# A decoder layer on Trainium2: the delta stage with 32x32 inverted diagonal blocks and a re-written scan

## The chip, the cores and the metric

The kernel runs on one core of a Trainium2 chip. The metric is the device time of one execution in microseconds (us). A core has TensorE (PE; its weight loads are shown apart as PEld), VectorE (DVE), ScalarE (ACT), GpSimd (POOL) and SyncE (SP), which only issues DMAs here. The engines run their own instruction streams in order and meet through semaphores.

## What is computed

One layer: conditioning, a gated DeltaNet mixer, output projection with layer norm, expert routing, 32 experts, and a combine step. Only the mixer is touched. Per head and per chunk of tokens it needs (`C` is 64 in the reference; the kernel uses chunks of 128, which is the same recurrence):

```
lmat = einsum('bhnid,bhnjd->bhnij', kb, k) * decay * strict
amat = lmat + eye(C)
u = triangular_solve(amat, vb, unit_diagonal=True)
w = triangular_solve(amat, kb * exp(gc), unit_diagonal=True)
qk = einsum('bhnid,bhnjd->bhnij', q, k) * decay
# scan over chunks:
v_new = un - wn @ S
o = (qn * exp(gn)) @ S + qkn @ v_new
S = S * exp(g_last) + (kn * exp(g_last - gn)).T @ v_new
```

## The kernel before

The delta stage is `deltanet_phase`. It works on 32 items; an item is one of 8 heads in one of 4 quarters of the sequence. An item holds QT=4 tiles (chunks) of 128 tokens, so most of its arrays are 128x512. The state `S` of a head is 128x128.

The order of the work is written out by hand, one list for each engine (`item(i)` in each block). On PE an item consists of small 128x128 products and transposes, and of 96 large 128x512 products that project inputs of later items (`fill(n)` issues n of them). The large ones are spread as filling between the small ones: 6 (`FILL_Q`), 12 (`FILL_K`), then 5 and 4 around each level, 6 (`FILL_W`), and 5 and 4 in each of the four scan steps.

The triangular inverse of `amat` is built in four pieces of work:

- `scale_keys(i+1)` on DVE (line 1080 on) makes the column scales and `lower` (the masked gram `lmat` of item i+1), inside item i.
- `fetch_base(i+1)` on SP stores `lower` to HBM (line 683) and loads the 16x16 diagonal blocks as `base_l`, on 32 partitions (line 688). `invert_base(i+1)` on POOL (lines 769 to 786) inverts them by 14 steps of two dependent instructions, L775 and L779. `spread_base(i+1)` on SP stores the blocks (line 694) and loads them as `base_b` (line 697).
- `spread_inverse(i+1)` on DVE (line 1043) puts them on the diagonal of `inv`. It is the first DVE instruction of item i+1.
- Three levels on PE double the block size from 16 to 128. Each has products `lower x inv`, a transpose of `inv`, a mask on DVE (`merge`, line 1055), second products, and an addition on DVE (`update`, lines 1061 and 1064).

The scan then takes four steps. `k_beta x inv_t` gives `w`, negated into `w_neg` by ACT; a step computes `inv_t x v_beta + w_neg x S`, copies it (`v_new`), and updates `S`.

The convolutions of q, k and v are four DVE taps each. `act_k`, the active k, has one buffer, so the k of item i+1 is made (line 1036) at the start of item i. In items 0 to 5 the weights of item i+2 are also split in high and low parts, in four pieces: `split_high` on ACT (line 869), `split_low` on POOL (line 797). From item 6 on the split weights come back from HBM, 4 MB for an item.

Of the kernel before, what the change touches and what calls it, by code (L numbers as in the profile page):

```python
# [61 lines left out]
BASE = 16  # L62
NB = P // BASE
FIRST_LEVEL = 4
LEVELS = 3
ROW = BASE * QW + BASE


class Handed:

    def __init__(self, nc, ctx):
# [6 lines left out]
        self.base_mask = sb("base_mask", [P, P])  # L78
        self.state = sb("state", [P, H, P])
# [17 lines left out]
def conditioning_phase(nc, handed, c, x, ada_w, ada_b, w_in, conv_w, norm_g, a_log, dt_bias, hm_rows, cum_rows):  # L97

    with ExitStack() as ctx:
# [81 lines left out]
        def _(pool):  # L181
# [17 lines left out]
            done = 2  # L199
# [320 lines left out]
FILL_Q, FILL_K, FILL_MID, FILL_NEXT, FILL_W, FILL_V, FILL_S = 6, 12, 5, 4, 6, 5, 4  # L520


def deltanet_phase(nc, handed, hm_rows, cum_rows, w_split, low_rows, base_rows, w_in, ada_w, ada_b, mod_rows, mixed):

    with ExitStack() as ctx:
# [3 lines left out]
        ident, level_mask, base_mask, state, halo, halves, half_norm_g = (  # L529
            handed.ident, handed.level_mask, handed.base_mask, handed.state, handed.halo, handed.halves, handed.half_norm_g)  # L530
        conv_in = sb("conv_in", [P, 2, TAPS - 1 + QW])
        conv_acc = sb("conv_acc", [P, 2, QW])
        tanh = sb("tanh", [P, 2, QW])
        act_q, act_k, act_v = (sb(f"act_{n}", [P, QW]) for n in "qkv")
# [11 lines left out]
        prod = sb("prod", [P, QW])  # L546
        k_beta = [sb(f"k_beta{i}", [P, QW]) for i in range(2)]
# [3 lines left out]
        base_l = sb("base_l", [QT * NB, BASE, BASE])  # L551
        base_t = sb("base_t", [QT * NB, BASE, BASE])
        base_u = sb("base_u", [QT * NB, BASE * BASE // 4])
        base_b = sb("base_b", [P, QT, BASE])

        w_neg, v_new, o_norm, q_grown = expo, sq_k, v_beta, act_q
# [27 lines left out]
        def slots(name):  # L584
# [14 lines left out]
        k_beta_done, k_end_done, v_beta_done, attn_done, attn_masked, lower_done, inv_made = sems(  # L599
            "k_beta_done k_end_done v_beta_done attn_done attn_masked lower_done inv_made")  # L600
        base_step, base_made = sems("base_step base_made")
        level_p, level_pm, level_q, level_inv, level_tr, level_trc = (
            sems(f"{n}_a {n}_b") for n in "level_p level_pm level_q level_inv level_tr level_trc".split())
        w_mm, w_done, o_ready, o_sq, o_sum_done, o_c1, o_c2, o_c3, o_c4, o_c5, o_s_done, o_scaled, o_tr, o_done = sems(
            "w_mm w_done o_ready o_sq o_sum_done o_c1 o_c2 o_c3 o_c4 o_c5 o_s_done o_scaled o_tr o_done")
        scan_v, scan_vs, scan_s, scan_st = (sems(" ".join(f"{n}{t}" for t in range(QT))) for n in "scan_v scan_vs scan_s scan_st".split())
# [5 lines left out]
        ACC = (0, 1, 0)  # L612
# [26 lines left out]
        def _(sp):  # L639
# [39 lines left out]
            def fetch_base(i):  # L679

                sp.wait_ge(lower_done, i + 1)
                after(low_loaded, 16 * QT * i)
                sp.dma_start(low_rows[0:P * QW].rearrange("(p w) -> p w", p=P), lower[i % 2][:]).then_inc(low_stored, 16)
                sp.wait_ge(low_stored, 16 * (i + 1))
                after(base_made, i)
                blocks = low_rows.rearrange("(n m) -> n m", n=NB)[:, 0:BASE * QW].rearrange("n (c t r) -> n c t r", c=BASE, t=QT)
                for t in range(QT):
                    sp.dma_start(base_l[t * NB:(t + 1) * NB], blocks[:, :, t, 0:BASE]).then_inc(low_loaded, 16)

            def spread_base(i):  # L690

                sp.wait_ge(base_made, i + 1)
                after(base_loaded, 16 * i)
                sp.dma_start(base_rows.rearrange("(q m) -> q m", q=QT * NB), base_t[:].rearrange("q r c -> q (r c)")).then_inc(base_stored, 16)
                sp.wait_ge(base_stored, 16 * (i + 1))
                after(inv_made, i)
                sp.dma_start(base_b[:], base_rows.rearrange("(t n r c) -> (n r) t c", t=QT, n=NB, r=BASE)).then_inc(base_loaded, 16)
# [15 lines left out]
            fetch_base(0)  # L713
            load_cum(1)
            spread_base(0)
            for i in range(ITEMS):
# [11 lines left out]
                if i + 1 < ITEMS:  # L728
                    fetch_base(i + 1)
# [27 lines left out]
        def _(pool):  # L757
# [1826 lines left out]
```

## Time and profile before

| | us |
|---|---|
| median of 3 runs | 2889.87 (2888.67 to 2893.59) |
| the profiled execution | 2891.48, span 2889.8 |
| delta stage | about 120 to 1525 of the span |
| busy share of the span: PE, DVE, ACT, POOL | 84%, 62%, 36%, 44% |

The profile is of one execution. What lies outside its span is 1.7 us. A busy share is a mean over stages with different limits; the stage in question is read by its own rows. The granted clock is TensorE's, as a share of full speed (1.00 is 2.4 GHz, 0.50 is 1.2 GHz). A timeline row can merge several instructions; the number behind the x says how many.

### The profile page before, as it was taken

The page shows a single profiled execution, that of the slowest core. Times are in us where ns is not written, and L with a number is a line of the kernel's source. Part 1 is how long each engine was busy: PE and PEld are TensorE (multiplying, and loading weights), DVE is VectorE, ACT ScalarE, POOL GpSimd, SP SyncE. Part 2 cuts the span into 40 slices and gives each one's busy share as a digit, 9 for nine tenths or more (in the row PEclk, how much of TensorE's full clock was granted, in tenths as well). Part 3 has the DMA queues.
Part 4 walks back from the last instruction along what each step waited for, and adds up shares of the span by engine and source line. Part 5 has one row for each costly group of instructions (what it writes and reads, how often), then busy time and mean ns, then how long its engine had stood idle before and what let it go on. Part 6 is the DMA issues. An engine that isn't in the chain of part 4 may idle for free. (4 is left out here: it accounts for less than half of the span.)

```text
span 2889.8 us, 43917 instructions
## 1 busy us (share of the span) xinstructions
PE 2430.8 (84%) x13430; PEld 2031.7 (70%) x13431; DVE 1781.7 (62%) x2899; ACT 1052.4 (36%) x1865; POOL 1268.6 (44%) x1785
## 2 busy tenths in 40 slices
PE   6567879999999999999996995299999999999800
PEld 3456767877888787888865885288888888888700
DVE  1456666666667666666665776564466856466357
ACT  3323232333233323332321111264466746465222
POOL 1365544443434344334423554252356644355166
PEclk9789999999999999999998997599999999999955
DMA  8533444433243323352345442494689977688575
GB/s 340 209 105 117 164 133 154 155 137 137 89 161 135 139 84 138 135 198 96 126 188 179 147 145 103 160 364 176 239 307 382 345 293 277 251 323 312 209 272 208
DMA packets 250820, 566.06 MB, mean 196 GB/s; under 512 B 54956, under 2 KB 105396, under 8 KB 241332
## 3 DMA queue, kind: packets, MB, share of 16 engines
q1 hardware_dynamic: 226900, 480.25, 45.6%
q0 software_dynamic: 11808, 43.00, 4.4%
q10 hardware_dynamic: 11968, 41.03, 3.5%
q8 instruction: 74, 1.21, 0.2%
q14 instruction: 70, 0.57, 0.1%
HBM read 446.32 MB, written 117.88 MB: 195 GB/s over the span
## 5 line engine op out<-in xcount | busy, mean ns | idle before, releaser
L1251 PE MATMUL handed_pa<-handed_hm,handed_w_hi 128*128 128x512 f32 x2016 | 661.8, 410 | 2.3 <-ACT delta_conv_in L893 2.3
L2107 POOL TENSOR_TENSOR expert_down_lo<-expert_raw,expert_down_hi 128x1024 fp32r<-128x1024 f32 x128 | 329.1, 2602 | 203.2 <-ACT expert_down_hi L2143 203.2
L1251 PE MATMUL handed_pa<-handed_hm,handed_w_lo 128*128 128x512 f32 x1008 | 417.6, 414 | 0.0
L1251 PEld LDWEIGHTS handed_pa<-handed_hm,handed_w_hi 128*128 128x128 f32 x2016 | 361.4, 192 | 56.0 <-ACT delta_conv_in L893 3.0
L2200 DVE TENSOR_TENSOR expert_up_lo<-expert_raw,expert_up_hi 128x1024 fp32r<-128x1024 f32 x256 | 328.6, 1353 | 13.9 <-ACT expert_up_hi L2143 13.1
L908 ACT ACTIVATE delta_tanh<-delta_conv_acc 128x512 f32<-128x512 f32 x96 | 60.6, 631 | 591.2 <-DVE delta_conv_acc L1018 591.2
L1018 DVE SCALAR_TENSOR_TENSOR delta_conv_acc<-delta_conv_in,handed_conv_all,delta_conv_acc 128x512 f32<-128x512 f32 x288 | 263.7, 916 | 4.6
L2143 ACT CAST expert_up_hi<-expert_raw 128x1024 fp32r<-128x1024 f32 x256 | 246.9, 1063 | 53.1 <-DMA expert_raw<-in_w_up 53.1
L1251 PEld LDWEIGHTS handed_pa<-handed_hm,handed_w_lo 128*128 128x128 f32 x1008 | 191.4, 190 | 34.3
L1279 PE MATMUL delta_b<-delta_inv,delta_lower 128*128 128x128 f32 x768 | 124.9, 287 | 59.5 <-ACT delta_k_end L921 54.8
L2295 PE MATMUL expert_p_gate<-expert_up_hi,expert_x_hi 128*128 128x512 f32 x384 | 155.6, 405 | 13.2 <-DVE expert_x_lo L2206 10.0
L1279 PEld LDWEIGHTS delta_b<-delta_inv,delta_lower 128*128 128x128 f32 x768 | 109.5, 198 | 79.4 <-issue 67.6
L817 POOL TENSOR_TENSOR delta_root<-delta_norm_sq,handed_halves 128x8 f32<-128x8 f32 (+1 forms) x33 | 53.5, 1621 | 238.7 <-DVE delta_norm_sq L1168 227.8
L2212 DVE TENSOR_TENSOR expert_hid<-expert_p_upp,expert_gate_s 128x512 f32<-128x512 f32 x48 | 33.2, 692 | 196.3 <-ACT expert_gate_s L2153 196.3
L775 POOL TENSOR_TENSOR delta_base_u<-delta_base_l,delta_base_t 32x14 f32<-32x14 f32 (+6 forms) x448 | 137.3, 306 | 35.3
L779 POOL TENSOR_TENSOR delta_base_t<-delta_base_t,delta_base_u 32x14 f32<-32x14 f32 (+6 forms) x448 | 136.8, 305 | 35.1
L2295 PE MATMUL expert_p_upp<-expert_up_hi,expert_x_lo 128*128 128x512 f32 x384 | 150.9, 393 | 0.0
L2295 PE MATMUL expert_p_gate<-expert_up_lo,expert_x_hi 128*128 128x512 f32 x384 | 150.4, 392 | 0.0
L2295 PE MATMUL expert_p_upp<-expert_up_hi,expert_x_hi 128*128 128x512 f32 x384 | 150.4, 392 | 0.0
L2295 PE MATMUL expert_p_gate<-expert_up_hi,expert_x_lo 128*128 128x512 f32 x384 | 150.2, 391 | 0.0
L2295 PE MATMUL expert_p_upp<-expert_up_lo,expert_x_hi 128*128 128x512 f32 x384 | 150.2, 391 | 0.0
L839 POOL TENSOR_TENSOR delta_o_s<-delta_o_s,delta_o_sum 128x4 f32<-128x4 f32 x32 | 16.1, 502 | 289.8 <-DVE delta_o_sum L1195 289.8
(346 smaller groups left out, 5567.4 us busy)
## 6 DMA issues: line engine op xcount, KB each, us to landing
expert_raw<-in_w_gate SPq DMA_DIRECT2D x128, 512.0 KB, 7.1
expert_raw<-in_w_up SPq DMA_DIRECT2D x128, 512.0 KB, 8.4
expert_raw<-in_w_down SPq DMA_DIRECT2D x64, 1024.0 KB, 9.0
handed_w_hi<-w_split SPq DMA_DIRECT2D x24, 2048.0 KB, 7.8
handed_w_lo<-w_split SPq DMA_DIRECT2D x24, 2048.0 KB, 12.6
y_rows<-expert_y_out ACTq DMA_DIRECT2D x50, 512.0 KB, 6.5
handed_w_raw<-in_w_in SPq DMA_DIRECT2D x128, 128.0 KB, 2.6
w_split<-handed_w_hi SPq DMA_DIRECT2D x8, 2048.0 KB, 6.5
```

The lines of the kernel that those rows point to most:

```text
L775: nc.gpsimd.tensor_tensor(new, base_l[:, j, j + 1:].unsqueeze(2).to_broadcast([QT * NB, rows, cols]), base_t[:, j:j + 1, 0:cols].to_broadc ...
L779: nc.gpsimd.tensor_tensor(base_t[:, j + 1:, 0:cols], base_t[:, j + 1:, 0:cols], new, ALU.subtract).then_inc(base_step, 1)
L817: nc.gpsimd.tensor_tensor(root[i % 2][:, s], norm_sq[:, s], halves[:, s], ALU.pow).then_inc(root_done, 1)
L908: nc.scalar.activation(tanh[:, TANH[c], :], src, ACT.Tanh, scale=0.5).then_inc(tanh_done[c], 1)
L1018: nc.vector.scalar_tensor_tensor(conv_acc[:, a, :], conv_in[:, a, j:j + QW], w, conv_acc[:, a, :], ALU.mult, ALU.add).then_inc(tap[j][c], 1)
L1251: last = nc.tensor.matmul(bank_of(c, i)[:], w[i % 2][:, k, c, :], hm[:, (i // KT) % 2, (0, 1, 0)[part], k, :], start=(n == 0), stop=(n == ...
L1279: last = nc.tensor.matmul(one(out, t), one(lhs, t), one(rhs, t), start=True, stop=True)
L2107: nc.gpsimd.tensor_tensor(lo, raw[i][:, j, :], hi.bitcast(F32), ALU.subtract).then_inc(lo_made[i], 1)
L2143: nc.scalar.copy(hi, raw[i][:, j, :]).then_inc(hi_made[i], 1)
L2200: nc.vector.tensor_tensor(lo, raw[i][:, j, :], hi.bitcast(F32), ALU.subtract).then_inc(lo_made[i], 1)
L2212: nc.vector.tensor_tensor(hid[:], p_upp[:], gate_s[:], ALU.mult).then_inc(hid_done, 1)
L2295: last = nc.tensor.matmul(p[:], a[:, k, :], w[:, k, n * DE:(n + 1) * DE], start=(k == 0 and s == 0), stop=(k == KT - 1 and s == 2))
```

## The change

- The diagonal blocks are 32x32 instead of 16x16 (`BASE`), 16 blocks for an item. Each block stands on 8 partitions; every partition holds the whole block (`base_l`) and makes 4 of its 32 columns (`OWN`), on all 128 partitions. `invert_base` becomes 31 steps of two dependent instructions on 128 x (4 x 31) down to 128 x (4 x 1) elements. The two masks behind them are gone; a copy of a stored identity stands ahead of them.
- `LEVELS` is 2 instead of 3. The spread blocks arrive transposed in `inv_t`; four more PE transposes and one ACT copy (`turn_base`) make `inv`. Only the last level transposes `inv`.
- The store and load of `lower` move from SP to ACT (`store_lower`, four DMAs of 32 x 4 x 32 elements; `load_lower`, one DMA of 128 x 4 KB).
- `w` is not made. A scan step multiplies the state by k itself (`scan_k`), DVE forms `v_beta` scaled from it (`carried_values`), PE multiplies by `inv_t`, DVE negates. `k_beta` and `w_neg` are gone.
- k has two buffers, and the k of item i+2 is made at the end of item i.
- The first tap of each convolution moves from DVE to ACT. `split_low` of pieces 0 and 1 moves from POOL to DVE; POOL does `roots(i)` behind `invert_base(i+1)`.
- `spread_inverse(i)` stands behind the masked gram `attn` and ahead of `scale_keys(i+1)` on DVE.

```
-BASE = 16
+BASE = 32
-FIRST_LEVEL = 4
-LEVELS = 3
+FIRST_LEVEL = 5
+LEVELS = 2
+BLOCKS = QT * NB
+GROUPS = P // BLOCKS
+OWN = BASE // GROUPS
...
-FILL_Q, FILL_K, FILL_MID, FILL_NEXT, FILL_W, FILL_V, FILL_S = 6, 12, 5, 4, 6, 5, 4
+FILL_Q, FILL_K, FILL_BASE, FILL_MID, FILL_NEXT, FILL_V, FILL_O, FILL_CARRY, FILL_NEW, FILL_STATE = 6, 4, 8, 5, 4, 3, 4, 3, 4, 4
...
+                nc.gpsimd.tensor_scalar(base_t[:], base_eye[:], 1.0, 1.0, ALU.mult, ALU.mult).then_inc(base_step, 1)
+                pool.wait_ge(low_loaded, 16 * (i + 1))
+                for k in range(BASE - 1):
+                    cols = BASE - 1 - k
+                    new = base_u[:, 0:OWN * cols].rearrange("q (c r) -> q c r", r=cols)
...
+                    nc.gpsimd.tensor_tensor(new, base_l[:, k, k + 1:].unsqueeze(1).to_broadcast([P, OWN, cols]),
+                                            base_t[:, :, k:k + 1].to_broadcast([P, OWN, cols]), ALU.mult).then_inc(base_step, 1)
...
+                    last = nc.gpsimd.tensor_tensor(base_t[:, :, k + 1:], base_t[:, :, k + 1:], new, ALU.subtract)
...
+            def load_lower(i):
+                act.wait_ge(low_stored, 16 * NB * (i + 1))
+                after(base_made, i)
+                act.dma_start(base_l[:].rearrange("p c r -> p (c r)"),
+                              low_rows.rearrange("(q m) -> q m", q=BLOCKS).unsqueeze(1).to_broadcast([BLOCKS, GROUPS, BASE * BASE])
+                              ).then_inc(low_loaded, 16)
...
+                    nc.tensor.matmul(one(b5, t), one(act_k[i % 2], t), S(i), start=True, stop=True).then_inc(scan_k[t], 1)
+                    if t == 0:
+                        pe.wait_ge(q_grown_done, V)
                     nc.tensor.matmul(one(b3, t), one(q_grown, t), S(i), start=True, stop=False)
-                    fill(FILL_V)
+                    fill(FILL_CARRY)
+                    pe.wait_ge(scan_u[t], V)
+                    nc.tensor.matmul(one(b0, t), one(inv_t, t), one(v_beta, t), start=True, stop=True).then_inc(scan_v[t], 1)
+                    fill(FILL_NEW)
```

**DVE at the start of an item.** Before, from `spread_inverse` (L1043) to `lower` (L1077):

```order
L1043 TENSOR_TENSOR delta_inv<-delta_base_b,handed_base_mask 128x512
L1036 SCALAR_TENSOR_TENSOR delta_act_k<-delta_tanh,delta_conv_acc 128x512
L1072 TENSOR_SCALAR delta_expo<-delta_cum_row,handed_scal_all 128x128 x4
L1077 SCALAR_TENSOR_TENSOR delta_attn<-delta_b,delta_col_s,delta_decay 128x128 x4
L1121 TENSOR_TENSOR delta_v_beta<-delta_b,delta_o_s 128x512
L1084 TENSOR_REDUCE delta_sums<-delta_sq_k 128x4
```

Now, the same place (L1040 is `spread_inverse`, the last row is `lower` of the next item):

```order
L1069 TENSOR_SCALAR delta_expo<-delta_cum_row,handed_scal_all 128x128 x4
L1074 SCALAR_TENSOR_TENSOR delta_attn<-delta_b,delta_col_s,delta_decay 128x128 x4
L1040 TENSOR_TENSOR delta_inv_t<-delta_base_b,handed_base_mask 128x512
L1081 TENSOR_REDUCE delta_sums<-delta_sq_k 128x4
L1084 TENSOR_SCALAR delta_norm_sq<-delta_sums 128x4
L1086 RECIPROCAL delta_inv_sq<-delta_norm_sq 128x4
L1090 TENSOR_TENSOR delta_col_s<-delta_inv_sq,handed_scal_all 128x4
L1093 TENSOR_TENSOR delta_kend_s<-delta_col_s,handed_scal_all 128x4
L1074 SCALAR_TENSOR_TENSOR delta_lower<-delta_b,delta_col_s,delta_decay 128x128 x4
```

The silu of k has left this place, and `lower` of item i+1 still stands behind the spread inverse of item i.

**ACT in the first half of an item (i of 6 or more).** Before:

```order
L947 ACTIVATE delta_sq_q<-delta_b 128x512
L928 ACTIVATE delta_sq_k<-delta_b 128x512
L931 ACTIVATE delta_decay<-delta_expo 128x512
L921 ACTIVATE delta_k_beta<-delta_b,handed_scal_all 128x128 x4
L921 ACTIVATE delta_k_end<-delta_b,delta_kend_s 128x128 x4
L908 ACTIVATE delta_tanh<-handed_pa 128x512
L917 ACTIVATE delta_inv_t<-delta_b 128x256 x2
```

Now (L898 is `turn_base`, L904 `take_transpose` at the last level, L892 the tanh of v, L911 and L916 the store and load of `lower`):

```order
L949 ACTIVATE delta_sq_q<-delta_b 128x512
L892 ACTIVATE delta_tanh<-handed_pa 128x512
L929 ACTIVATE delta_decay<-delta_expo 128x512
L932 ACTIVATE delta_sq_k<-delta_b 128x512
L898 ACTIVATE delta_inv<-delta_b 128x512
L922 ACTIVATE delta_k_end<-delta_b,delta_kend_s 128x128 x4
L911 DMA low_rows<-delta_lower 32x4x32 x4
L904 ACTIVATE delta_inv_t<-delta_b 128x256 x2
L892 ACTIVATE delta_tanh<-delta_conv_acc 128x512
L916 DMA delta_base_l<-low_rows 128x1x1024
```

The load of the blocks, which stood on SP behind its own store alone, is now behind `take_transpose` and the tanh of v on ACT.

**SP in an item.** Now:

```order
L677 DMA handed_w_hi<-w_split 128x4096
L677 DMA handed_w_lo<-w_split 128x4096
L687 DMA delta_cum_row<-cum_rows 128x512
L700 DMA mixed<-delta_o_out 128x512
L693 DMA base_rows<-delta_base_t 128x128
L696 DMA delta_base_b<-base_rows 128x4x32
```

Two issues of the chain are left on SP, those behind the inversion (L693 and L696); the next item's weights stand behind them.

## Rows read from the trace of the kernel before

**Rows 1.** Windows: us, busy us of PE, PEld, DVE, ACT, POOL, clock, DMA share, GB/s.

```profile
466.30:1492.00 1025.70, 961.21 (x5926) 828.49 (x5924) 679.87 (x1519) 323.20 (x838) 413.57 (x991) 1.00 0.35 132
```

**Rows 2.** POOL's timeline (start us, us, instruction): mask of `attn` in items 1, 6, 31.

```profile
209.78 0.64 POOL L822 TENSOR_SCALAR_AFFINE_SELECT delta_attn<-delta_attn 128x512 f32<-128x512 f32 x1 [4.13 <-DVE delta_attn L1077]
...
466.27 0.64 POOL L822 TENSOR_SCALAR_AFFINE_SELECT delta_attn<-delta_attn 128x512 f32<-128x512 f32 x1 [4.13 <-DVE delta_attn L1077]
...
1492.05 0.64 POOL L822 TENSOR_SCALAR_AFFINE_SELECT delta_attn<-delta_attn 128x512 f32<-128x512 f32 x1 [1.50 <-DVE delta_attn L1077]
```

**Rows 3.** PE's timeline, start of item 19; in brackets idle time before, and who ended it.

```profile
1003.83 0.66 PE L1284 MATMUL delta_b<-handed_ident,delta_act_k 128*128 128x128 f32 x4 [1.78 <-DVE delta_act_k L1036]
1004.32 1.06 PE L1274 MATMUL delta_b<-delta_act_k 128*128 128x128 f32 x8
1005.13 0.71 PE L1251 MATMUL handed_pa<-handed_hm,handed_w_hi 128*128 128x512 f32 x2
...
1007.27 0.62 PE L1251 MATMUL handed_pa<-handed_hm,handed_w_hi 128*128 128x512 f32 x2
...
1009.16 0.68 PE L1279 MATMUL delta_b<-delta_inv,delta_lower 128*128 128x128 f32 x4 [1.05 <-ACT delta_k_end L921]
```

**Rows 4.** POOL's timeline in the first inversion, with DVE idle.

```profile
145.46 0.20 POOL L775 TENSOR_TENSOR delta_base_u<-delta_base_l,delta_base_t 32x14 f32<-32x14 f32 x1
...
149.34 0.27 POOL L775 TENSOR_TENSOR delta_base_u<-delta_base_l,delta_base_t 32x56 f32<-32x56 f32 x1
149.69 0.28 POOL L779 TENSOR_TENSOR delta_base_t<-delta_base_t,delta_base_u 32x56 f32<-32x56 f32 x1
```

**Rows 5.** POOL's timeline in item 19: a 128x512 subtraction, and the inversion for item 20.

```profile
1000.49 1.29 POOL L805 TENSOR_TENSOR handed_hm<-handed_hm 128x512 fp32r<-128x512 f32 x1
...
1016.00 0.61 POOL L769 TENSOR_SCALAR delta_base_t<-delta_base_l 32x256 f32<-32x256 f32 x1 [0.80 <-DMA delta_base_l<-low_rows]
...
1018.37 0.72 POOL L775 TENSOR_TENSOR delta_base_u<-delta_base_l,delta_base_t 32x36 f32<-32x36 f32 x1
...
1028.43 0.50 POOL L786 TENSOR_SCALAR_AFFINE_SELECT delta_base_t<-delta_base_t 32x256 f32<-32x256 f32 x1
```

**Rows 6.** DVE's timeline, items 19 and 20.

```profile
1006.35 0.68 DVE L1084 TENSOR_REDUCE delta_sums<-delta_sq_k 128x4 f32<-128x512 f32 x1
...
1007.88 1.12 DVE L1077 SCALAR_TENSOR_TENSOR delta_lower<-delta_b,delta_col_s,delta_decay 128x128 f32<-128x128 f32 x4
...
1017.46 1.53 DVE L1018 SCALAR_TENSOR_TENSOR delta_conv_acc<-delta_conv_in,handed_conv_all,delta_conv_acc 128x512 f32<-128x512 f32 x2
...
1043.71 0.68 DVE L1043 TENSOR_TENSOR delta_inv<-delta_base_b,handed_base_mask 128x512 f32<-128x512 f32 x1
```

**Rows 7.** SP's timeline: the load of `base_b`, in items 3 and 19.

```profile
348.96 0.37 SPq L697 DMA_DIRECT2D delta_base_b<-base_rows  x1
...
1031.30 0.37 SPq L697 DMA_DIRECT2D delta_base_b<-base_rows  x1
```

**Rows 8.** DMA issues of 1000 to 1045: queue, count, KB each, median us to landing.

```profile
delta_cum_row<-cum_rows SPq DMA_DIRECT2D x1, 256.0 KB, 3.0
...
delta_base_b<-base_rows SPq DMA_DIRECT2D x1, 32.0 KB, 1.8
```

**Rows 9.** DMA issues of 1740 to 1900, and of 262 to 467.

```profile
expert_gate<-mod_rows SPq DMA_DIRECT2D x1, 512.0 KB, 4.2
...
handed_w_raw<-in_w_in SPq DMA_DIRECT2D x56, 128.0 KB, 2.6
```

**Rows 10.** Windows around a stop of PE in item 3 (columns of rows 1).

```profile
319.00:322.00 3.00, 0.50 (x2) 0.54 (x3) 2.20 (x8) 1.62 (x5) 0.55 (x1) 0.52 0.87 228
...
325.00:328.00 3.00, 3.00 (x17) 2.54 (x16) 1.80 (x6) 1.39 (x3) 0.03 (x1) 0.85 0.12 11
```

**Rows 11.** ACT's and POOL's timelines in item 4: the split of weight pieces 0 and 1.

```profile
363.77 1.06 ACT L869 ACTIVATE handed_w_hi<-handed_w_raw 128x1024 fp32r<-128x1024 f32 x1 [1.58 <-DMA handed_w_raw<-in_w_in]
...
365.19 4.69 POOL L797 TENSOR_TENSOR handed_w_lo<-handed_w_raw,handed_w_hi 128x1024 fp32r<-128x1024 f32 x2
```

More of the change, by code:

```diff
@@ L198, in _ @@
             nc.gpsimd.memset(handed.base_mask[:], 1.0).then_inc(masks, 1)
-            done = 2
+            nc.gpsimd.memset(handed.base_eye[:], 0.0).then_inc(masks, 1)
+            done = 3
+            for m in range(BLOCKS):
+                pool.wait_ge(masks, done)
+                nc.gpsimd.affine_select(out=handed.base_eye[:], in_=handed.base_eye[:], compare_op=ALU.not_equal, fill=1.0,
+                                        base=BASE * m, pattern=[[-1, OWN], [1, BASE]], channel_multiplier=-OWN).then_inc(masks, 1)
+                done += 1
             block_of = handed.base_mask[:].rearrange("p (n c) -> p n c", n=NB)
@@ L1184, in item @@
                 for t in range(QT):
-                    new_values(i, t)
-                    if more:
-                        convolve(i + 1, Q_SLOT, t)
+                    carried_values(i, t)
+                    if more and t < 2:
+                        convolve(i + 1, Q_SLOT, 1 + 2 * t)
+                    if ahead and t == 3:
+                        convolve(i + 2, K_SLOT, 1)
+                    if t == 2:
+                        dve.wait_ge(sq_q_done, V)
+                        nc.vector.tensor_reduce(sums[:, 0], tiles(sq_q), AX.X, ALU.add).then_inc(sum_q_done, 1)
@@ new lines, in item @@
+                    new_values(i, t)
+                    if t == 2:
+                        dve.wait_ge(sum_q_done, V)
+                        dve.wait_ge(root_done, V)
+                        nc.vector.tensor_scalar(norm_sq[:, 0], sums[:, 0], 0.25, 1e-6, ALU.mult, ALU.add).then_inc(norm_q_done, 1)
+                    if more and t == 0:
+                        convolve(i + 1, Q_SLOT, 2)
+                    if i > 0 and t == 1:
+                        gate_output(i - 1)
+                    if ahead and t == 3:
+                        convolve(i + 2, K_SLOT, 2)
@@ L1203, in item @@
                     add_bias(5)
[L1204 to L1208 removed]
+            for j in range(1, TAPS):
                 convolve(0, K_SLOT, j)
@@ L1324, in item @@
                 fill(FILL_K)
+                pe.wait_ge(inv_made, V)
+                after(scan_st[QT - 1], V - 1)
+                transposes(b1, inv_t).then_inc(base_tr, 1)
+                fill(FILL_BASE)
                 for l in range(LEVELS):
```

299 lines of the change are left out of this document (130 added, 169 removed).

## The prediction

> **What bounds the kernel now.** I read the windows first: from item 6 to item 31 PE is busy 961 of 1025.7 us at clock 1.00 [rows 1]. The starts of the `attn` masks give the period of an item: (1492.05 - 466.27)/25 = 41.0 us for items 6 to 31, and (466.27 - 209.78)/5 = 51.3 us for items 1 to 6, in which the weights are split [rows 2]. PE's timeline then shows where the steady item loses time: 1.78 us until `act_k` is there and 1.05 us until `k_end` is there, 2.8 us in all [rows 3]. So the steady item is bound by PE's own work, 38.2 us of it.
>
> A second cycle runs beside it, and the reader should find it, because the change works on it: `lower` of item i+1, its store, its load, POOL's inversion, store, load, `spread_inverse(i+1)`, and behind that on DVE `lower` of item i+2. Before, `lower` ends at 1009.0, the inversion runs from 1016.00 to 1028.93 (12.9 us), `base_b` is issued at 1031.30 and landed at 1033.1; DVE spreads it only at 1043.71, with no idle time before it [rows 5 to 8]. The cycle has 10.6 us to spare.
>
> **What PE gains.** Four transposes take 0.49 us; eight issues, which are four 128x128 products, take 0.81 us to the next start; nine large products take 1007.27 - 1005.13 = 2.14 us, 0.24 us each [rows 3]. The third level had 8 products and 4 transposes, the 4 products of `w` go, and a scan step has five products before and after. With 8 transposes of levels gone and 4 of the base added, an item loses 12 products (2.4 us) and 4 transposes (0.5 us). The second k buffer takes away the 1.78 us. The other wait may stay. PE would need 41.0 - 2.9 - 1.8 = 36.3 us for an item, 35.3 if the other wait went too. DVE loses first taps, a level and four halves of masks, and wins `carried_values`; at 680 of 1025.7 us busy [rows 1] it is no bound in a steady item. The first taps, three ACT operations of 0.6 us, lie in ACT's idle time.
>
> **The inversion.** 62 dependent instructions replace 28 and three larger ones. Alone, an instruction takes 0.20 us at 14 elements and 0.27 to 0.28 at 56, and the next one starts 0.08 us after its end (149.34 + 0.27 to 149.69) [rows 4]. A 128x512 subtraction takes 1.29 us [rows 5]. On 128 partitions with 4 x c elements, c from 31 to 1, I take 0.182 us + 1.67 ns an element up to 56, and from there the line from 0.275 at 56 to 1.29 at 512, which is 2.23 ns an element. For one kind: 14 sizes up to 56 make 3.25 us, 17 above it make 17 x 0.275 + 612 x 0.00223 = 6.04 us. Twice 9.3 is 18.6, and 62 gaps of 0.08 are 5.0: 23.6 us alone. If the cost stopped growing at 56 elements, it would be 22 us. This price carries the forecast; no row has 124 elements on 128 partitions, so both ends go into the range. The Trainium skill (GPSIMD Engine Reference, "Elementwise — side-by-side cycle accounting") speaks against the change: GpSimd needs about 2.6 cycles an element with two inputs and VectorE is the engine for such work. An estimate by that page is 3968 elements x 2.17 ns = 8.6 us above the fixed parts, where my two slopes give 7.3; the period would be 1.3 us longer.
>
> Beside DVE it is longer: at 1018.37 an instruction of 36 elements takes 0.72 us, against some 0.24 by the line above, while DVE runs taps with two SBUF inputs (1017.46, two in 1.53 us) [rows 5, 6]. Some 0.45 us are lost for each such DVE instruction. Behind the load stand eight of them (three taps each of q and k, two silus): 3.6 us. That makes 27.2 us; with none lost 23.6, with twelve at 0.5 us 29.6. The Trainium skill (SBUF — State Buffer, "SBUF: two separate sides") says that such a DVE operation and a GpSimd operation hold a shared port pair exclusively, for the whole instruction. By that rule up to 0.74 us are lost each, 5.9 us instead of 3.6; the row above lies between nothing and that.
>
> **The new cycle, from the end of `spread_inverse(i)` as 0.** DVE has `kend` 1.5 us later (1006.35 to 1007.88) and `lower` 1.1 us after that [rows 6], at 2.6. ACT makes `k_end` in 1.1 us, ready at 2.8, then issues the four stores, 0.37 us each as SP's issue takes [rows 7], until 4.3. PE transposes the base (0.5 us), fills 8 (1.9), waits for `k_end` until 2.8, four products 0.8, fill 5 1.2, second products 0.8, fill 4 1.0, products and transposes of the last level 1.3: 7.9 us. ACT copies the last half (0.4), then the tanh of v (0.6), with the latencies between them 9.2 us. Only then is `load_lower(i+1)` issued; the store has had 4.9 us. Before, store and load took 7.0 us together (1009.0 to 1016.00) [rows 5, 6], so 4.9 us are about what the store needs, and I add nothing for it. Was the load issued right behind the store, this place would be 7 us instead of 9.
>
> In this cycle PE stands idle before the base, and the clock follows such a stop: in the window from 319 PE is busy for the last 0.5 us only and the clock is 0.52; in the window from 325 it is 0.85 again, so it came back near 325.9, 4.4 us after the work did [rows 10]. Some 4.5 us of work run at half speed: what was done by 2.8 is done by 4.7. The load's issue moves to 11.1 us.
>
> The load of 512 KB: 4.2 us, as `expert_gate` of the same 128 x 4 KB; 3.0 us at least, as `cum_row` of half the size [rows 8, 9]. Inversion 27.2. From its end to the issue of `base_b` 2.4 us (1028.93 to 1031.30), landing 1.8 [rows 5, 7, 8]. Spread 0.7 and 0.1 latency. The cycle is 11.1 + 4.2 + 27.2 + 4.2 + 0.8 = 47.5 us.
>
> That is more than the 36.3 us of PE and more than the 41.0 before. PE then waits 11 us of every item for the inverse; the saved products and the k buffer lie in that wait and bring nothing. 25 items from 6 on: 25 x (47.5 - 41.0) = +162 us.
>
> **Items with splits (0 to 5).** `base_b` is issued 2.6 us before 0. Behind it on SP stand the stores of 4 MB of split weights and the loads of the next pieces; the split of piece 0 starts 14.8 us after that issue (348.96 to 363.77) [rows 7, 11], at 12.2. `split_high` takes 1.1; `split_low` on DVE, twice the elements of the 0.68 us spread [rows 6], 1.4, and it stands ahead of the masks of level 0. They end at 15.4. Second products and two additions: 16.9; taps 2 and 3 of v: 18.4; `split_low` of piece 1: 19.8. The last piece is loaded behind that (four issues some 2.2 us, landing 2.6 [rows 9]), 24.6; high and low parts on ACT and POOL 1.1 and 2.4 (4.69 for two [rows 11]), with latencies 28.3. POOL's inversion is behind it: 28.3 + 27.2 + 4.2 + 0.8 = 60.5. Against 51.3 that is 9.2 us in each of six items, +55 us. If the pieces arrived early and the blocks' load alone decided, it would be some 20 us in all.
>
> At the end, the last item's PE work is 3 to 5 us shorter: -4. The identities made on POOL (16 masks of 128x128) lie in its wait for ACT in the conditioning stage.
>
> **Sum.** 2891.5 + 162 + 55 - 4 = 3104 us by the profiled execution; the median lies 1.6 lower, 3103.
>
> **Rivals.**
> *PE stays the bound (faster).* The cycle would have to be under 41 us. With an inversion of 22 us, a load of 3.0 us and PE's clock kept at 1.00 (9.2 instead of 11.1) it is 9.2 + 3.0 + 22 + 4.2 + 0.8 = 39.2: -1.8 us in 25 items, +20 in the first six, about 2865 us. To reach PE's own 36.3 us the inversion had to take 19 us, 0.23 us an instruction without a gap lengthened; that would give -118 and some 2790. For it: the instruction price is extrapolated. Against: three terms have to lie at their low ends at once.
> *The cycle lies lower but above 41 us (slower).* One of the terms small, as 43 to 45 us: 2950 to 3040.
> *A longer cycle (much slower).* Weights of 4 MB are in flight in the first 10 us, so the store and load take 2 us more, and the port costs 6 us: 52 us, +275, +70 in the first items, 3230. The point from which any of these decide is where the chain passes 41 us; 6.5 us more than that are forecast.
>
> **Chances.** The forecast cycle, 45 to 50 us: 0.60. The lower one above 41: 0.17. The longer one: 0.11. Faster: 0.09. Within 0.2% (6 us, about what this kernel's measurement can tell from no change): 0.03. The range for 8 in 10 reaches from the lower cycle to the edge of the longer one, 2950 to 3190.
>
> **What the changed profile would show.** `spread_inverse` (L1040) with idle time ended by the DMA of `base_b`, in every item; PE idle some 10 us before the base's transposes; its clock at half there; the inversion at 27 us; the masks of `attn` 47 us apart from item 6 on and 60 before. If L1040 has no idle time and PE is busy throughout, the forecast is wrong; if the inversion is under 22 us, its instruction price is the wrong term.

## The result and the profile after

| | us, median | range of the runs | ratio to before, 95% interval |
|---|---|---|---|
| before | 2890.08 | 2888.67 to 2893.59 | |
| changed | 3143.82 | 3140.58 to 3145.25 | 1.0874 [1.0856, 1.0893] |

The kernel became 8.7% slower. The forecast of 3103 us had the side and most of the size: +213 us forecast, +254 measured. The profiled execution spans 3143.6 us, and 2889.8 before. By the `attn` masks of items 0, 6 and 31, which stand at 176.42, 540.78 and 1746.13 now, and at 162.57, 466.27 and 1492.05 before, the difference of the spans divides into +13.9 us ahead of item 0, +60.7 in items 0 to 6, +179.6 in items 6 to 31 and -0.3 behind them.

The mask has moved within the item, though. In the last item it stood 3.6 us behind the spread inverse and stands 0.7 behind it now; in item 0 it stood 3.4 us behind and stands 1.1 ahead. So the outer terms are better read from the spreads themselves (177.54, 538.85 and 1745.43 now; 159.14, 462.61 and 1488.42 before): +18.4, +57.8, +180.8 and -3.2. The last spread, before and now:

```profile
1488.42 0.68 DVE L1043 TENSOR_TENSOR delta_inv<-delta_base_b,handed_base_mask 128x512 f32<-128x512 f32 x1
```

```profile
1745.43 0.69 DVE L1040 TENSOR_TENSOR delta_inv_t<-delta_base_b,handed_base_mask 128x512 f32<-128x512 f32 x1 [10.05 <-DMA delta_base_b<-base_rows]
```

The page of the changed kernel, its busy times and granted clock, then its costliest groups (line, engine, operands, shapes, count | busy us, mean ns | idle time before, releaser):

```profile
PE 2397.5 (76%) x12534; PEld 1995.3 (63%) x12535; DVE 1721.2 (55%) x2815; ACT 1040.4 (33%) x1705; POOL 1583.3 (50%) x2811
...
PEclk8777887889889889889888799859999999999955
...
L771 POOL TENSOR_TENSOR delta_base_u<-delta_base_l,delta_base_t 128x124 f32<-128x124 f32 (+30 forms) x992 | 340.4, 343 | 496.1 <-DMA delta_base_l<-low_rows 420.1
...
L775 POOL TENSOR_TENSOR delta_base_t<-delta_base_t,delta_base_u 128x124 f32<-128x124 f32 (+30 forms) x992 | 348.7, 352 | 77.7
...
L1297 PE MATMUL delta_b<-handed_ident,delta_inv_t 128*128 128x128 f32 x128 | 35.7, 434 | 339.8 <-DVE delta_inv_t L1040 339.8
L1040 DVE TENSOR_TENSOR delta_inv_t<-delta_base_b,handed_base_mask 128x512 f32<-128x512 f32 x32 | 22.2, 692 | 391.3 <-DMA delta_base_b<-base_rows 391.3
```

The windows view of items 6 to 31, to be held against [rows 1]:

```profile
540.78:1746.13 1205.35, 929.17 (x5214) 794.89 (x5213) 648.26 (x1443) 311.21 (x709) 679.72 (x1792) 0.88 0.34 123
```

PE was busy 961 of 1025.7 us; now it is busy 929 of 1205, and for about as long as it was idle before the base's transposes (339.8 us in 32 items, 10.6 each) the reader finds `spread_inverse` waiting for `base_b` (391.3 us, 12.2 each). The mean clock of the stretch went from 1.00 to 0.88. DVE, which had no idle time ahead of the spread [rows 6], waits there in every item.

One turn of the cycle, from the changed kernel's timeline (start us, us, instruction, [idle before <- releaser]):

```profile
1078.48 0.69 DVE L1040 TENSOR_TENSOR delta_inv_t<-delta_base_b,handed_base_mask 128x512 f32<-128x512 f32 x1 [11.56 <-DMA delta_base_b<-base_rows]
...
1081.31 1.13 DVE L1074 SCALAR_TENSOR_TENSOR delta_lower<-delta_b,delta_col_s,delta_decay 128x128 f32<-128x128 f32 x4
...
1082.47 1.84 ACTq L911 DMA_DIRECT2D low_rows<-delta_lower  x4
...
1089.78 0.62 ACT L892 ACTIVATE delta_tanh<-delta_conv_acc 128x512 f32<-128x512 f32 x1
...
1090.83 0.55 ACTq L916 DMA_DIRECT2D delta_base_l<-low_rows  x1
...
1095.23 0.40 POOL L771 TENSOR_TENSOR delta_base_u<-delta_base_l,delta_base_t 128x124 f32<-128x124 f32 x1 [13.90 <-DMA delta_base_l<-low_rows]
...
1122.16 0.32 SPq L693 DMA_DIRECT2D base_rows<-delta_base_t  x1
...
1123.69 0.37 SPq L696 DMA_DIRECT2D delta_base_b<-base_rows  x1
...
1125.76 0.69 DVE L1040 TENSOR_TENSOR delta_inv_t<-delta_base_b,handed_base_mask 128x512 f32<-128x512 f32 x1 [11.60 <-DMA delta_base_b<-base_rows]
```

The transfers issued from 1078 to 1125 (KB each, us from issue to landing; the two rows of weights are those issued at 1124, and the ones beside this item's stores took 8.1 and 12.5):

```profile
handed_w_hi<-w_split SPq DMA_DIRECT2D x1, 2048.0 KB, 7.8
handed_w_lo<-w_split SPq DMA_DIRECT2D x1, 2048.0 KB, 12.8
delta_base_l<-low_rows ACTq DMA_DIRECT2D x1, 512.0 KB, 4.3
...
low_rows<-delta_lower ACTq DMA_DIRECT2D x4, 16.0 KB, 6.9
```

Counted from the end of the spread at 1079.17:

| term | forecast | measured |
|---|---|---|
| issue of `load_lower` | 11.1 | 1090.83 - 1079.17 = 11.7 |
| load, to the first product on POOL | 4.2 | 1095.23 - 1090.83 = 4.4 |
| inversion, to the issue of its store | 27.2 | 1122.16 - 1095.23 = 26.9 |
| its way back, to the start of the spread | 4.2 | 3.6 |
| spread | 0.8 | 0.7 |
| cycle | 47.5 | 47.3 |

The clock in this item (windows: us, busy us of PE, clock, DMA share, GB/s):

```profile
1078.00:1081.00 3.00, 1.77 (x6) 0.50 1.00 324
1081.00:1084.00 3.00, 3.00 (x10) 0.50 1.03 431
1084.00:1087.00 3.00, 3.00 (x21) 0.89 1.03 438
1087.00:1090.00 3.00, 3.00 (x22) 1.00 0.63 228
1117.00:1120.00 3.00, 0.00 (x0) 0.80 0.00 0
```

The clock falls in the wait (0.80 in the last row) and is at 0.50, the 1.2 GHz level, until about 1084.7; PE had done nothing for 9.8 us before 1079.23. The DMA column shows what the forecast's sum left out: from 1078 to 1087 the DMA engines are full.

### The profile page after: what moved, and what is told of

It is laid out like the page before. It is cut to its first block and busy times, and to the rows that moved or that the text cites. A ratio compares the mean times of both kernels' runs of the same rounds, so it can differ in the third digit from the quotient of the medians.

```text
span 3143.6 us, 42574 instructions
## 1 busy us (share of the span) xinstructions
PE 2397.5 (76%) x12534; PEld 1995.3 (63%) x12535; DVE 1721.2 (55%) x2815; ACT 1040.4 (33%) x1705; POOL 1583.3 (50%) x2811
## 5 line engine op out<-in xcount | busy, mean ns | idle before, releaser
L1264 PE MATMUL handed_pa<-handed_hm,handed_w_hi 128*128 128x512 f32 x2016 | 740.1, 435 | 53.0 <-ACT delta_conv_in L875 30.4
L771 POOL TENSOR_TENSOR delta_base_u<-delta_base_l,delta_base_t 128x124 f32<-128x124 f32 (+30 forms) x992 | 340.4, 343 | 496.1 <-DMA delta_base_l<-low_rows 420.1
L1264 PEld LDWEIGHTS handed_pa<-handed_hm,handed_w_hi 128*128 128x128 f32 x2016 | 386.2, 203 | 111.8 <-issue 29.7
L1264 PE MATMUL handed_pa<-handed_hm,handed_w_lo 128*128 128x512 f32 x1008 | 437.5, 434 | 0.0
L775 POOL TENSOR_TENSOR delta_base_t<-delta_base_t,delta_base_u 128x124 f32<-128x124 f32 (+30 forms) x992 | 348.7, 352 | 77.7
L2213 DVE TENSOR_TENSOR expert_up_lo<-expert_raw,expert_up_hi 128x1024 fp32r<-128x1024 f32 x256 | 328.0, 1351 | 13.0 <-ACT expert_up_hi L2156 12.1
L1297 PE MATMUL delta_b<-handed_ident,delta_inv_t 128*128 128x128 f32 x128 | 35.7, 434 | 339.8 <-DVE delta_inv_t L1040 339.8
L1297 PEld LDWEIGHTS delta_b<-handed_ident,delta_inv_t 128*128 128x128 f32 x128 | 22.9, 217 | 353.4 <-DVE delta_inv_t L1040 353.4
L1006 DVE SCALAR_TENSOR_TENSOR delta_conv_acc<-delta_conv_in,handed_conv_all,delta_conv_acc 128x512 f32<-128x512 f32 x288 | 226.1, 785 | 30.2 <-ACT delta_conv_acc L879 28.9
L1040 DVE TENSOR_TENSOR delta_inv_t<-delta_base_b,handed_base_mask 128x512 f32<-128x512 f32 x32 | 22.2, 692 | 391.3 <-DMA delta_base_b<-base_rows 391.3
L2308 PE MATMUL expert_p_gate<-expert_up_hi,expert_x_hi 128*128 128x512 f32 x384 | 155.5, 405 | 12.2 <-DVE expert_x_lo L2219 9.6
L898 ACT ACTIVATE delta_inv<-delta_b 128x512 f32<-128x512 f32 x32 | 19.1, 597 | 413.0 <-PE delta_b L1297 413.0
L2109 POOL COPY expert_index<-expert_table 128x1 int32 (+1 forms) x50 | 25.1, 503 | 222.0 <-PE expert_p_x L2269 219.4
## 6 DMA issues: line engine op xcount, KB each, us to landing
handed_w_lo<-w_split SPq DMA_DIRECT2D x24, 2048.0 KB, 12.5
```

The costliest lines, as they stand in the source:

```text
L771: nc.gpsimd.tensor_tensor(new, base_l[:, k, k + 1:].unsqueeze(1).to_broadcast([P, OWN, cols]), base_t[:, :, k:k + 1].to_broadcast([P, OWN, ...
L775: last = nc.gpsimd.tensor_tensor(base_t[:, :, k + 1:], base_t[:, :, k + 1:], new, ALU.subtract)
L1006: nc.vector.scalar_tensor_tensor(conv_acc[:, a, :], conv_in[:, IN[c], j:j + QW], conv_all[:, i % H, c, j:j + 1], conv_acc[:, a, :], ALU.mu ...
L1040: nc.vector.tensor_tensor(inv_t[:].rearrange("p (t n c) -> p t n c", t=QT, n=NB), base_b[:].unsqueeze(2).to_broadcast([P, QT, NB, BASE]), ...
L1264: last = nc.tensor.matmul(bank_of(c, i)[:], w[i % 2][:, k, c, :], hm[:, (i // KT) % 2, (0, 1, 0)[part], k, :], start=(n == 0), stop=(n == ...
L1297: last = nc.tensor.transpose(one(out, t), one(src, t), ident[:])
```

## The experiments

Every ratio is to the kernel before, run on the same chip. "Period" is the distance of the `attn` masks; the usual period is the median of 21 of the 25 items from 6 on, without the four long ones that the next section names (46.8 us in the changed kernel; their mean is 47.0).

**Five steps fewer** (`e1_steps26`), the last steps of the inversion left out, so that the inverse is incomplete:

```diff
-            steps = 2 * (BASE - 1)
+            STEPS = 26
+            steps = 2 * STEPS
...
-                for k in range(BASE - 1):
+                for k in range(STEPS):
```

> The changed kernel with the last 5 of the 31 steps of each inversion left out (the 10 smallest GpSimd instructions, so the inverse is incomplete; nothing else changes). Theory C, the cycle of lower, store, load, inversion, store, load, spread inverse sets the period of an item: ten instructions of 0.19 to 0.21 us and ten gaps of 0.08 are 2.8 us, with their share of the port losses up to 3.3, and they come off each of 31 periods one to one: -87 to -102 us, about 3050 us, period 44.2 us from item 9 on. Theory W, PE's work and its waits for DVE and ACT set the period and the idle time before the base's transposes only shows where PE happens to wait: no change, 3144.

Measured 3051.93 us, ratio 1.0557 [1.0527, 1.0588]; the usual period is 44.0 us. Ten instructions of about 0.21 us with gaps of 0.08, 2.9 us, were taken from the inversion, and the mean period of items 6 to 31 fell by 3.0 us (48.2 to 45.2). The cycle decides.

**Sixteen steps fewer** (`e2_steps15`): the same edit with 15.

> The changed kernel with the last 16 of the 31 steps of each inversion left out (32 GpSimd instructions; the inverse is incomplete). Theory C: 32 instructions are 10.2 us by the fitted price, 12 with their port losses; the cycle falls from 47.2 to some 35 us and PE's own work takes over, which the forecast put at 36.3 us. So the period is 36 to 37 us from item 9 on, 49 in items 1 to 5, and the time some 2790 us. Theory W: no change. If the period followed the cycle all the way, it would be 35.

Measured 2788.84 us, ratio 0.9647 [0.9606, 0.9688]. The usual period is 36.2 us, and PE is busy 708 of 740 us:

```profile
640.00:1380.00 740.00, 708.43 (x4145) 606.65 (x4144) 512.96 (x1157) 250.32 (x569) 376.72 (x792) 0.99 0.43 155
```

Once the cycle is out of the way, PE's own work sets the item, and it is what the prediction gave it, 36.3 us. (The period is the evidence here, not the whole time: behind the first product of the experts this run is 14 us shorter than the changed kernel, 1006.1 us against 1020.1, presumably since the incomplete inverse routes tokens otherwise.)

**PE kept warm** (`e3_warm`): 44 identity products ahead of PE's wait for the base; their result is not used.

```diff
                 transposes(b1, inv_t).then_inc(base_tr, 1)
...
+                for n in range(44):
+                    nc.tensor.matmul(one(b1, n % QT), ident[:], ident[:], start=True, stop=True)
                 pe.wait_ge(inv_made, V)
```

> The changed kernel with 44 products of the identity by itself issued on PE before it waits for the base (9.5 us in the 9.9 us in which it is idle; their result is overwritten). It keeps TensorE's clock up. Theory K, the path of the cycle to the load's issue goes through PE at half clock: the load is issued 1.9 us earlier, -48 us or more over 25 periods, 3096 us. Theory S, the store of the blocks, which lands only near the load's issue, is as late as PE's path: the clock is back at 1.00 and the load is issued at most 0.4 us earlier, -10 us, 3134 us.

Measured 3144.12 us, ratio 1.0876 [1.0845, 1.0908], no change; the clock is 0.99 from 700 to 1400, and the usual period still 46.7 us. The load's issue in one item:
```profile
1079.82 0.69 DVE L1040 TENSOR_TENSOR delta_inv_t<-delta_base_b,handed_base_mask 128x512 f32<-128x512 f32 x1 [11.97 <-DMA delta_base_b<-base_rows]
...
1089.83 0.62 ACT L892 ACTIVATE delta_tanh<-delta_conv_acc 128x512 f32<-128x512 f32 x1
...
1091.77 0.55 ACTq L916 DMA_DIRECT2D delta_base_l<-low_rows  x1
```

The tanh of v ends 9.9 us behind the spread instead of 11.2 (1090.45 - 1080.51, and 1090.40 - 1079.17 above), but the load is issued 11.3 us behind it instead of 11.7. What ACT waited for in items 6 to 31, of the changed kernel and then of this one (us in total, times, longest us):

```profile
ACT delta_inv_t L904 <- PE delta_b L1358: 160.4, 50, 7.0
...
ACT delta_conv_in L873 <- DMA low_rows<-delta_lower: 66.8, 23, 11.2
```

```profile
ACT delta_inv_t L904 <- PE delta_b L1360: 137.8, 50, 7.1
...
ACT delta_conv_in L873 <- DMA low_rows<-delta_lower: 94.4, 24, 12.5
```

The 22.6 us that ACT no longer waits for PE it waits for the blocks' store instead (+27.6). The half clock is real, but the load that it would delay is not allowed before the store has landed.

**Twelve large products out of each item** (`e4_lean`): of the projections of v and k, the inner `w_lo` products are left out.

```diff
+                    if i >= 1 and part == 2 and c in (V_SLOT, K_SLOT) and 1 <= k < KT - 1:
+                        continue
```

> The changed kernel with 12 of the 96 large products of each item left out (part of the low-order terms of k and v; the result is less exact). PE does 2.7 us less per item. Theory C: PE only waits longer for the inverse, the time changes by less than 6 us: 3144. Theory W: -2.7 us in 31 periods, -84 us, 3060 us.

Measured 3133.08 us, ratio 1.0838 [1.0807, 1.087]: 10.7 us less, 0.3 us an item, where these products are worth 2.9 us of PE. That is more than the 6 us that were allowed for, but a tenth of what PE's work would have given. PE's work is not the bound.

**The load issued by SP** (`e6_loadsp`):

```diff
# SP, behind load_splits(i + 2)
+                if i + 1 < ITEMS:
+                    load_lower(i + 1)
# ACT, behind take_transpose(i) and tanh_half(i, V_SLOT)
-                if i + 1 < ITEMS:
-                    load_lower(i + 1)
```

> The load of the blocks is issued by SP, behind the issues of the weights, instead of by ACT behind the tanh of v. By the theory that the store of the blocks co-decides (it lands 9 us after lower, whoever asks), the load starts at most 0.5 us earlier: 3130 to 3144 us. By the rival of the forecast, that the load's place behind the tanh costs 2 to 4 us: 3040 to 3090 us.

Measured 3127.57 us, ratio 1.0806 [1.0788, 1.0824]: 16 us less, of which 6 us lie in items 6 to 31, 0.2 us an item. The place behind the tanh was by itself not what cost.

**The weights behind the load** (`e7_loadspw`): the same with `load_splits(i + 2)` put behind `load_lower(i + 1)`.

```diff
                 if i + 2 < H:
                     load_pieces(i + 2, 2, SPLIT_PIECES)
-                elif i + 2 < ITEMS:
-                    load_splits(i + 2)
+                if i + 1 < ITEMS:
+                    load_lower(i + 1)
+                if H <= i + 2 < ITEMS:
+                    load_splits(i + 2)
```

> As the run before, but the 4 MB of weights of item i+2 are issued behind the load of the blocks, so that the store of the blocks moves alone. If the store lands late because it shares the DMA engines with the weights, it lands some 2 to 3 us after its issue instead of 6.9 (12.4 in the items with a row of hm ahead): the load is issued about 4 us earlier, 25 x 4 + some 28 us: about 3020 us (2990 to 3060). If its time is that of its own small descriptors, nothing moves: 3130 to 3150 us. Weights that come too late for the projections would show as idle time of PE on w_hi or w_lo.

Measured 3006.53 us, ratio 1.0390 [1.0372, 1.0407]: 137 us less than the change, and 121 us less than `e6_loadsp`, from which it differs by the order of the issues on SP alone. The other order with the load left on ACT behind the tanh was not run. Its timeline:

```profile
875.33 0.68 DVE L1040 TENSOR_TENSOR delta_inv_t<-delta_base_b,handed_base_mask 128x512 f32<-128x512 f32 x1
...
879.73 1.76 ACTq L921 DMA_DIRECT2D low_rows<-delta_lower  x4
...
882.61 0.52 SPq L692 DMA_DIRECT2D delta_base_l<-low_rows  x1
883.23 0.54 SPq L677 DMA_DIRECT2D handed_w_hi<-w_split  x1
...
887.24 0.40 POOL L781 TENSOR_TENSOR delta_base_u<-delta_base_l,delta_base_t 128x124 f32<-128x124 f32 x1 [9.07 <-DMA delta_base_l<-low_rows]
```

and its transfers:

```profile
delta_base_l<-low_rows SPq DMA_DIRECT2D x1, 512.0 KB, 4.6
...
low_rows<-delta_lower ACTq DMA_DIRECT2D x4, 16.0 KB, 1.6
```

The store lands 1.6 us after its issue instead of 6.9, and the load is issued 6.6 us after the spread's end instead of 11.7. The usual period is 42.5 us, 4.4 less. The weights now come late, and PE waits 136 us for `w_lo` (4.0 at 896.91). That is no term of the cycle: the next spread starts at 918.54, and 6.6 us to the load's issue, 4.6 to the first product, 27.3 of inversion, 4.0 back and 0.7 of spread make the 43.2 us of this item.

**The pieces ahead of the stores** (`e8_swap`), in items 0 to 5:

```diff
-                if i + 2 < H:
-                    store_splits(i + 2)
                 if i + 3 < H:
                     load_pieces(i + 3, 0, 2)
+                if i + 2 < H:
+                    store_splits(i + 2)
```

> In items 0 to 5 the pieces of the next split are loaded ahead of the stores of the finished halves instead of behind them. By the prediction's account of these items (POOL's inversion stands behind the high and low parts of a piece that SP loads behind 4 MB of stores), the period of the first items falls from 61.4 us towards the 47 to 52 us of the cycle alone: 3144 - 5 x 10 = about 3090 us (3070 to 3110). If the DMA engines' own work bounds these items, it stays at 3135 to 3145 us.

Measured 3116.49 us, ratio 1.0779 [1.0761, 1.0797]: 27 us less, where 50 were expected. POOL's timeline in an early item, of the changed kernel (spread at 354.33) and of this one (spread at 339.98):

```profile
377.84 2.40 POOL L782 TENSOR_TENSOR handed_w_lo<-handed_w_raw,handed_w_hi 128x1024 fp32r<-128x1024 f32 x1 [20.95 <-ACT handed_w_hi L851]
383.42 2.44 POOL L782 TENSOR_TENSOR handed_w_lo<-handed_w_raw,handed_w_hi 128x1024 fp32r<-128x1024 f32 x1 [3.17 <-ACT handed_w_hi L851]
385.83 0.29 POOL L764 TENSOR_SCALAR delta_base_t<-handed_base_eye 128x128 f32<-128x128 f32 x1
```

```profile
359.26 2.60 POOL L782 TENSOR_TENSOR handed_w_lo<-handed_w_raw,handed_w_hi 128x1024 fp32r<-128x1024 f32 x1 [16.71 <-ACT handed_w_hi L851]
363.97 2.34 POOL L782 TENSOR_TENSOR handed_w_lo<-handed_w_raw,handed_w_hi 128x1024 fp32r<-128x1024 f32 x1 [2.11 <-ACT handed_w_hi L851]
366.29 0.29 POOL L764 TENSOR_SCALAR delta_base_t<-handed_base_eye 128x128 f32<-128x128 f32 x1
```

The inversion does stand behind POOL's two low parts, as the prediction had it. Behind the spread it begins 31.5 us later in the changed kernel and 26.3 here (385.83 - 354.33, 366.29 - 339.98). The stores account for 5 us of the pieces' lateness; the rest stays, since the pieces' own loads, high parts and low parts still come first.

**Blocks of 16x16 in the changed kernel** (`e5_b16`): `BASE = 16`, `FIRST_LEVEL = 4`, `LEVELS = 3`, and the waits of the level in the middle. All else of the change is kept.

```diff
-BASE = 32
+BASE = 16
...
-FIRST_LEVEL = 5
-LEVELS = 2
+FIRST_LEVEL = 4
+LEVELS = 3
...
-                take_transpose(i)
+                take_transpose(i, 1)
                 tanh_half(i, V_SLOT)
+                take_transpose(i, 2)
```

> The changed kernel with blocks of 16x16 and three levels again (one part of the change undone: the substitution is 30 instructions of 60 to 4 elements instead of 62 of 124 to 4); the rest of the change stays. By the theory that the cycle decides: the inversion falls from 26.8 us to about 12, the load to some 2 us, while the third level adds some 3 us to the part ahead of the load's issue: 47.3 - 14.8 - 2 + 3 = 33 to 34 us, under PE's own work, which is 36.3 + 2 = some 38.5 us with the third level. The period of an item is then 38 to 39 us and the time 3144 - 25 x 8.5 - some 60 in the first six items - 10 in the first inversion = about 2800 us (2770 to 2850), faster than both kernels. By the rival that the store of the blocks beside the weights decides, the period stays above 41 us and the time above 2880.

Measured 2805.07 us, ratio 0.9699 [0.9682, 0.9715]: 3.0% faster than before. The windows view of items with a period of 37.9 us shows PE full at the whole clock:

```profile
679.67:1324.00 644.33, 634.42 (x3866) 549.38 (x3866) 452.69 (x1053) 221.92 (x519) 254.22 (x674) 1.00 0.38 141
```

So the rest of the change, the second k buffer and the state times k among it (and the 16x16 blocks standing on all 128 partitions), is worth 87 us (2892 to 2805), and the step from 16x16 to 32x32 blocks costs 339 us on top of them (2805 to 3144).

**Both together** (`e9_b16swap`), 16x16 blocks with the pieces ahead of the stores:

> Blocks of 16x16 with three levels, and in items 0 to 5 the pieces of the next split loaded ahead of the stores of the finished halves. With 16x16 blocks alone the first items have a period of 48.3 us and the later ones 37.9. The swap took 4.5 us of 60.5 from each of the first items with 32x32 blocks. If the same place decides here, they fall to some 44 us: 2805 - 5 x 4.5 = about 2782 us (2770 to 2795). If PE or the DMA engines bound them at 48 us, nothing moves: 2800 to 2808 us.

Measured 2814.69 us, ratio 0.9742 [0.9717, 0.9766]: a miss, 10 us slower than without the swap. The first items have a period of 51 us instead of 48.3. ACT's timeline there, without and with the swap:

```profile
258.57 3.67 ACTq L911 DMA_DIRECT2D low_rows<-delta_lower  x8
262.36 2.25 ACT L851 ACTIVATE handed_w_hi<-handed_w_raw 128x1024 fp32r<-128x1024 f32 x2 [3.73 <-DMA handed_w_raw<-in_w_in]
```

```profile
263.99 6.25 ACTq L911 DMA_DIRECT2D low_rows<-delta_lower  x8
270.36 2.00 ACT L851 ACTIVATE handed_w_hi<-handed_w_raw 128x1024 fp32r<-128x1024 f32 x2 [6.32 <-issue]
```

ACT's eight issues take 6.25 us instead of 3.67 and hold up the high part behind them. With the swap the 4 MB of stores are in flight at that moment. That they are what stretches the issues was not tried apart, but the changed kernel has the same pattern: its four issues take 4.2 to 4.4 us in the seven items with 4 MB of weight stores issued shortly before, and 1.8 us in the other 25. Those stores cannot be all of it, since in the later items of `e5_b16`, where there are none of them, the eight take up to 5.6 us; the cause stays open.

**32x32 blocks with both orders** (`e11_spw_swap`):

> 32x32 blocks with both moves of transfers: the load of the blocks on SP with the weights behind it (3006.5 us alone) and the pieces ahead of the stores in items 0 to 5 (3116.5 us alone, 27 us less than the change). If they act in different items they add: about 2980 us (2970 to 2992), still slower than before, since the cycle of 42.5 us that is left is above the 41.0 us of the kernel before.

Measured 2983.57 us, ratio 1.0317 [1.0295, 1.0339]. The two moves add up (-137 and -27; -160 together), and the 32x32 blocks are still slower than the kernel before: the 42.5 us that are left of the cycle are above its 41.0. The fastest kernel of this study is `e5_b16`. (`e2_steps15` is faster but leaves half of the substitution out.)

## Why the prediction was right, and where it was off

- **The bound of the kernel before and the second cycle beside it: right.** The cycle had 10.6 us to spare; the inversion grew by 14, and the cycle took over. `e1_steps26` and `e4_lean` show it from both sides, and `e5_b16`, with the short inversion back, has PE full again.
- **PE's item at 36.3 us, hidden in the wait: right.** 36.2 us in `e2_steps15`.
- **The inversion, 27.2 us: right, 26.9.** Its parts: 62 instructions alone would take 18.8 us, from the shortest of each size in the trace (0.40 and 0.42 us for 124 elements, 0.20 for 4), against 18.6 forecast; the gaps 5.0; beside DVE they take 21.5 us on average ((340.4 + 348.7)/32), so 2.7 us are lost there, where 3.6 were forecast. From 4 to 124 elements the products grow by 1.7 ns an element, (0.40 - 0.20)/120. The Trainium skill (GPSIMD Engine Reference, "Elementwise — side-by-side cycle accounting") has some 2.6 cycles, 2.17 ns, for each. In the sizes of the inversion the rows are cheaper, and the measurement decides; from 124 to 1024 elements they agree with that figure, (2.34 - 0.42)/900 = 2.1 ns, by the low part at 363.97 in `e8_swap`. One sum was off: with no growth above 56 elements the prediction's own terms give 20.8 us, not 22, and the cycle of its faster rival would be 38.0 us instead of 39.2. The measured 26.9 leaves that rival far off either way.
- **The issue of the load, 11.1 us: the size right, one step of it wrong.** The step "4.9 us are about what the store needs, and I add nothing for it" failed. The store takes 1.6 us alone and 6.9 beside the 4 MB of weights, and lands 11.7 us behind the spread; PE's chain with the half clock in it, forecast at 11.1, ends at 11.2. Two paths of nearly one length hold the load. To take away the clock's term (1.3 us here, 1.9 forecast) was worth nothing by itself (`e3_warm`), to take the load off PE's chain 0.2 us an item (`e6_loadsp`), and with the store early as well it was 4.4 us (`e7_loadspw`). That the size came out right with one of the two paths left out is luck. The prediction had this contention among its rivals, as 2 us more of store and load; it did not see that the term was already in the usual item, hidden beside PE's chain. The Trainium skill (DMA: Bandwidth & Descriptors, "Issuing engines are not separate DMA queues") says that transfers issued from two engines share the same 16 DMA engines; the trace agrees, with a store on ACT's queue delayed by weights on SP's, 1.6 us to 6.9.
- **25 items x 6.5 = +162: measured +180.8 by the spreads, +179.6 by the masks.** The step that failed is that every item was taken to be alike. In 21 of the 25 the mean period is 47.0 us, 0.5 under the forecast; the four that begin at 540.78, 596.18, 980.39 and 1455.71 have 55.4, 53.6, 54.3 and 54.7 us, since more is in flight there. The third of them, on ACT:

```profile
983.13 1.82 ACTq L911 DMA_DIRECT2D low_rows<-delta_lower  x4
...
997.50 0.55 ACTq L916 DMA_DIRECT2D delta_base_l<-low_rows  x1
998.18 0.20 ACT L873 ACTIVATE delta_conv_in<-handed_halo 128x3 f32<-128x3 f32 x1 [6.68 <-DMA low_rows<-delta_lower]
```

The 2 MB of `hm` issued at 978.11 stand ahead of the weights, and the stores land 12.0 us after their issue by the median. The second is like it (12.1 us). In the first the last 4 MB of split weights are being stored ahead of the weights' load, and it is 15.5 us. In the fourth it is 4 MB for the next stage that are issued just ahead of the weights, and the stores land 9.1 us after their issue by the median. With the weights moved (`e7_loadspw`) these four items have 45.0 to 47.2 us. The four cost 218.0 - 4 x 47.5 = 28 us above the forecast, and the other 21 gave 10 back.
- **Items 0 to 5, +55: right, +57.8 by the spreads (+60.7 by the masks).** The period was 61.3 to 62.6 us from item 1 on, 60.5 forecast. Of the two causes given for it, POOL's order was right, and the stores of the split weights were a smaller part of it than the working had (`e8_swap`: 27 us instead of 50 in all).
- **The start, nothing: wrong, +18.4 us.** This term was left out. The first inversion has nothing beside it to hide it, and the prediction itself had the price of it. The last instruction of the first inversion before, then the first and the last one now:

```profile
155.29 0.50 POOL L786 TENSOR_SCALAR_AFFINE_SELECT delta_base_t<-delta_base_t 32x256 f32<-32x256 f32 x1
```

```profile
148.64 0.95 POOL L771 TENSOR_TENSOR delta_base_u<-delta_base_l,delta_base_t 128x124 f32<-128x124 f32 x1 [26.35 <-DMA delta_base_l<-low_rows]
...
173.83 0.20 POOL L775 TENSOR_TENSOR delta_base_t<-delta_base_t,delta_base_u 128x4 f32<-128x4 f32 x1
```

25.4 us (148.64 to 174.03) where it was 11.0 (144.77 to 155.79). That is 14.4 of the 18.4 us. `lower` stood 3.9 us later already (117.53 before, 121.43 now); its first store is issued between 117.41 and 122.59 in the variants, so a part of that is scatter. With 16x16 blocks (`e5_b16`) the first spread starts at 158.70 instead of 177.54.
- **The end, -4: right, -3.2.** It shows by the spreads alone; by the masks it is -0.3, because the mask of the last item was 3.6 us behind the spread and is 0.7 behind it now.

The missed terms are 18 at the start, 19 in the items from 6 on, 3 in the first ones and 1 at the end, 41 us in all; each of them made the forecast too low.

## What to carry to other kernels

Before work is moved from a busy engine to an idle one, draw the cycle that runs through the idle one and count its slack: here 10.6 us, and an inversion 14 us longer spent them, and all that the busy engine had saved went into its wait. Price the one-time pass at the start by itself; nothing covered it here. A small transfer that others wait for is to be issued with its successors ahead of the large ones that nobody waits for yet: the 64 KB store took 1.6 us alone, 6.9 beside 4 MB and 12.0 beside 6.

## What was not expected of the hardware

- The order of issues on SP was worth 121 us (`e6_loadsp` to `e7_loadspw`, 3.9% of the time), more than the 87 us that the change brings with the small blocks; the delayed transfer was on another queue (ACT's), and had 64 KB.
- Issues of DMAs on ACT are no fixed price: eight of 4 KB took 3.67 us in one item and 6.25 in the same item of a kernel with other transfers under way, 0.46 and 0.78 us each.
- An engine kept at 2.4 GHz through its wait (0.99 instead of 0.88) gave no time at all, because another wait ended at about the same moment.
